# Another order of the banded attention rounds, and of the bias rows and merge tiles around them

## The edit

The dense stage starts with keys and values of the first two groups, and the four bias-row tiles stand between the later ones; these tiles swap their pairs of banks. In the banded rounds TensorE goes scores r, values r-1, fill r, and VectorE goes bias of r, copy of fill r, scaling r-2. A merge tile waits for the scaling of the rounds whose rows it reads in place of the last round, and ScalarE's gates wait for the last values, and from the second tile on for the last scaling.

```diff
-DENSE = ([("e", q) for q in range(4)] + [x for g in range(4) for x in (("ks", g), ("vs", g))]
+DENSE = ([("ks", 0), ("vs", 0), ("ks", 1), ("vs", 1), ("e", 0), ("e", 1), ("ks", 2), ("vs", 2), ("e", 2),
+          ("ks", 3), ("vs", 3), ("e", 3)]
          + [x for p in range(2) for x in (("hk", p), ("hv", p))]
          + [("qs", mcl, g) for mcl in range(4) for g in range(4)])
@@ TensorE, bias_table
-                bank(2 * (q % 2) + k, (a_dense, ("e", q)))
-                ins = mm(PS(2 * (q % 2) + k)[:, :], antiI, ebias[:, sel, h0 + 4 * k:h0 + 4 * k + 4, :])
+                bank(2 - 2 * (q % 2) + k, (a_dense, ("e", q)))
+                ins = mm(PS(2 - 2 * (q % 2) + k)[:, :], antiI, ebias[:, sel, h0 + 4 * k:h0 + 4 * k + 4, :])
@@ TensorE, banded rounds
         for r in range(33):
             if r < 32:
                 slide_scores(r)
-                slide_fill(r)
             if r >= 1:
                 slide_values(r - 1)
+            if r < 32:
+                slide_fill(r)
@@ TensorE, merge
-                pe.wait_ge(v_slide, "y", 31)
+                pe.wait_ge(v_slide, "y", 16 + 4 * g + 3)
@@ ScalarE, bias rows
-                b = 1024 * (q % 2)
+                b = 1024 - 1024 * (q % 2)
@@ ScalarE, merge
-        act.wait_ge(v_slide, "y", 31)
         it = 0
         for m in range(8):
             for g in range(4):
                 tb = it % 2
                 pbase = 4 * tb
+                if it == 0:
+                    act.wait_ge(p_slide, "v", 31)
+                elif it == 1:
+                    act.wait_ge(v_slide, "y", 31)
@@ VectorE, banded rounds
-        def slide_biased(r):
+        def slide_biased(r, sel):
             half = r // 16
-            for sel in range(2):
-                dve.wait_ge(a_slide, "p", r, sel)
-                dve.wait_ge(a_dense, "e", 3)
-                p = Ps[2 * (r % 2) + sel].rearrange("p a (c d) -> p a c d", d=128)
-                e = ebias[:, sel, :, :].rearrange("p (a c) d -> p a c d", a=2)[:, :, 4 * half:4 * half + 4, :]
-                tt(p, p, e, ALU.mult).then_inc(*v_slide.up("p", r, sel))
+            dve.wait_ge(a_slide, "p", r, sel)
+            dve.wait_ge(a_dense, "e", 3)
+            p = Ps[2 * (r % 2) + sel].rearrange("p a (c d) -> p a c d", d=128)
+            e = ebias[:, sel, :, :].rearrange("p (a c) d -> p a c d", a=2)[:, :, 4 * half:4 * half + 4, :]
+            tt(p, p, e, ALU.mult).then_inc(*v_slide.up("p", r, sel))
+        def slide_filled(r):
+            dve.wait_ge(p_slide, "fill", r)
+            if r < 16:
+                g = r // 4
+                cp(qsT[1][:, r % 4, 512 * g:512 * g + 512], PS(7)[:, :]).then_inc(*v_slide.up("fill", r))
+            else:
+                cp(graw[:, r - 16, :], PS(7)[:, :]).then_inc(*v_slide.up("fill", r))
+
         for r in range(34):
+            if r < 32:
+                slide_biased(r, 0)
+                slide_biased(r, 1)
+                slide_filled(r)
             if r >= 2:
                 slide_scaled(r - 2)
-            if r < 32:
-                dve.wait_ge(p_slide, "fill", r)
-                if r < 16:
-                    g = r // 4
-                    cp(qsT[1][:, r % 4, 512 * g:512 * g + 512], PS(7)[:, :]).then_inc(*v_slide.up("fill", r))
-                else:
-                    cp(graw[:, r - 16, :], PS(7)[:, :]).then_inc(*v_slide.up("fill", r))
-            if r < 32:
-                slide_biased(r)
```

## The computation

```python
h = modulate(rmsnorm(x, g), sh1, sc1)
proj = h @ w_in                      # latent q/kv, banded q_s, k_s, v_s, gate logits gl_a, gl_b
y_mla = mla_attention(...)           # 8 heads, causal over 4096 tokens
# banded: blocks of 128 queries against the block before and their own; 16 query heads, 2 key heads
s = einsum(q_block, k_band) * 64**-0.5 + rel_bias[:, bucket(pos_q - pos_k)]
s = where(mask, s, -inf)
p = softmax(concat([s, sink]))[..., :-1]
y_swa = einsum(p, v_band)
merged = sigmoid(gl_a + b_a) * (y_mla @ w_o_mla) + sigmoid(gl_b + b_b) * (y_swa @ w_o_swa)
x = x + ga1 * (merged @ w_o)
x = x + ga2 * (square(relu(modulate(rmsnorm(x), sh2, sc2) @ w_ff1)) @ w_ff2)
return rmsnorm(x, g_final)
```

## Where the time went without the edit

| | |
|---|---|
| time, three runs | 1337.39 us median (1334.51 to 1484.48) |
| profiled execution | 1332.87 us, span 1331.3 us on the slowest core |
| TensorE busy | 1202.7 us, 90% of the span |
| VectorE / ScalarE busy | 646.1 us / 648.1 us, 49% each |
| TensorE share of the chain that ended last | 79% |
| stretch 455 to 472 us | TensorE busy 12.12 of 17, granted clock 0.80 |
| stretch 525 to 637 us (banded rounds) | TensorE busy 99.40 of 112, ScalarE 86.91, VectorE 73.52, clock 1.00 |
| stretch 637 to 652 us | TensorE busy 11.63 of 15 |

### One profiled run, no edit

How to read it: one execution, slowest core, us unless ns; L and a number is a source line. 1 busy time by engine, 2 the same in 40 slices (tenths; PEclk the granted TensorE clock), 3 DMA queues, 4 the chain that set the end, 5 groups by cost and what they waited for, 6 DMA issues and landing times.

```text
span 1331.3 us, 19018 instructions; the slowest of 8 cores (1329.2 to 1331.3 us)
## 1 busy us (share of the span) xinstructions
PE 1202.7 (90%) x6552; PEld 567.1 (43%) x6674; DVE 646.1 (49%) x888; ACT 648.1 (49%) x864; POOL 203.5 (15%) x174
## 2 busy tenths in 40 slices
PE   0568699899989899888899999999999999999997
PEld 0233344444444453333344444444444444444445
DVE  3256755556656333666522223764443443444357
ACT  2257698988988723777522223763013003102343
POOL 2010173510027102010342321000000000000000
PEclk9979899999999999999999999999999999999999
DMA  9992755222093303230453345493232206000015
GB/s 185 200 139 43 121 158 90 85 33 33 1 114 109 49 1 33 24 29 1 90 49 37 28 64 138 104 150 55 29 53 43 32 7 89 1 0 1 0 64 190
DMA packets 97371, 89.05 MB, mean 67 GB/s; under 512 B 37072, under 2 KB 82944, under 8 KB 97152
## 3 DMA queue, kind: packets, MB, share of 16 engines
q0 software_dynamic: 72672, 51.03, 29.7%
q1 hardware_dynamic: 24608, 36.80, 8.9%
HBM read 127.03 MB, written 8.41 MB: 102 GB/s over the span
## 4 chain that ended last, share of the span: by engine, by line
PE 79%; DVE 9%; issue 4%; ACT 3%; DMA 3%; another core or an unknown queue 0%; DVEq 0%; POOL 0%; ACTq 0%; POOLq 0%
PE psb L488 79%; DVE arena L1403 4%; ACT arena L931 3%; DMA arena<-xo 3%; DVE arena L1198 2%; DVE arena L1206 2%; DVE arena L1209 1%; DVE arena L1202 0%; DVEq L63 0%; POOL arena L1584 0%; DVE arena L1463 0%; ACTq L63 0%; DVEq L1794 0%; DVE arena L1335 0%
## 5 line engine op out<-in xcount | busy, mean ns | idle before, releaser
L488 PE MATMUL psb<-arena 128*128 128x512 bf16 (+7 forms) x6552 | 1202.7, 345 | 121.6 <-ACT arena L931 35.2
L488 PEld LDWEIGHTS psb<-arena 128*128 128x128 bf16 (+2 forms) x6674 | 567.1, 99 | 756.9 <-issue 219.6
L931 ACT ACTIVATE arena<-psb 128x1024 bf16<-128x1024 f32 (+5 forms) x567 | 449.7, 845 | 419.2 <-PE psb L488 412.6
L1198 DVE TENSOR_TENSOR arena<-psb,arena 128x512 f32<-128x512 f32 (+4 forms) x190 | 124.6, 657 | 215.9 <-PE psb L488 160.2
L1198 DVE TENSOR_TENSOR arena<-arena 128x512 bf16<-128x512 f32 (+4 forms) x215 | 149.0, 705 | 164.7 <-ACT arena L931 146.2
L1206 DVE SCALAR_TENSOR_TENSOR arena<-psb,arena 128x512 f32<-128x512 f32 (+1 forms) x168 | 121.8, 725 | 133.9 <-PE psb L488 133.6
L931 ACT ACTIVATE arena<-arena 128x512 f32<-128x512 f32 (+6 forms) x184 | 123.7, 694 | 104.0 <-DVE arena L1206 70.0
L931 ACT ACTIVATE arena<-psb,arena 128x512 f32<-128x512 f32 (+2 forms) x109 | 77.0, 709 | 144.6 <-PE psb L488 142.9
L1209 DVE CAST arena<-psb 64x512 bf16<-64x512 f32 (+1 forms) x134 | 92.1, 688 | 91.6 <-PE psb L488 90.3
L1403 DVE RECIPROCAL arena<-psb 64x512 f32<-64x512 f32 x20 | 67.1, 3355 | 27.7 <-PE psb L488 26.9
L1695 POOL TENSOR_TENSOR arena<-arena 128x512 bf16<-128x512 f32 x32 | 40.5, 1270 | 170.7 <-DVE arena L1198 170.7
(11 more groups left out here) (26 smaller groups left out, 57.7 us busy)
## 6 DMA issues: line engine op xcount, KB each, us to landing
arena<-w_ff POOLq DMA_DIRECT2D x16, 1024.0 KB, 14.4
arena<-ada_w POOLq DMA_DIRECT2D x12, 1024.0 KB, 14.3
arena<-xo SPq DMA_DIRECT2D x16, 512.0 KB, 4.2
arena<-xo SPq DMA_DIRECT2D x4, 2048.0 KB, 10.3
out<-arena SPq DMA_DIRECT2D x12, 512.0 KB, 2.8
arena<-xo POOLq DMA_DIRECT2D x4, 1024.0 KB, 34.3
arena<-xs POOLq DMA_DIRECT2D x4, 1024.0 KB, 36.8
arena<-xs SPq DMA_DIRECT2D x8, 512.0 KB, 4.4
```

What stands on the lines that cost most here:

```text
L488: return eng.matmul(out, lhsT=lhsT, rhs=rhs, start=start, stop=stop)
L931: return eng.activation(out=out, in_=in_, func=func, **kw)
L1198: return eng.tensor_tensor(out=out, in0=in0, in1=in1, op=op)
```

## Expected

It took the banded rounds as bound by a cycle through four engines, turned into another by the new order: 17 us lost there, less 7 and 1.5 gained, +8 on 1335 to 1337 us, so 1344 us; range 1337 to 1351.

## Timing with the edit

Run time went up by 0.72%.

| | before | after |
|---|---|---|
| time, median | 1336.22 us | 1345.24 us (1344.04 to 1346.28) |
| ratio after / before | | 1.0072, 95% interval 1.0052 to 1.0091 |
| span on core 6 of the profiled execution | 1331.3 us | 1342.1 us |
| core 6, from the modulation matmuls of the seventh latent head to the first banded scores | 520.99 - 438.30 = 82.69 us | 514.15 - 439.21 = 74.94 us |
| core 6, from the first banded scores to the last banded values | 641.10 - 520.99 = 120.11 us | 653.05 - 514.15 = 138.90 us |

The account below looks back on a forecast made before the run.

Parts of the forecast that it names:

- The main cause: Banded rounds: values, fill, fill copy and scaling run in series, about 4.3 us a round, +17 us over some 31 rounds.
- ScalarE is not on this chain: Banded rounds: ScalarE's work, about 3.1 us a round, stays hidden.
- the cycle of before: Banded rounds before the change: bound by four engines, not TensorE alone, 3.75 us a round against 3.43 without a wait.
- The length of a round: Banded rounds: values and fill 2.83, copy and scaling 1.30, handovers 0.14 and 0.1; about 4.35 us, taken as 4.3.
- the first weights of the values might load ahead: TensorE in a banded round: early weight loads bring the round from about 4.35 to 4.3 us.
- The handovers: Banded rounds: VectorE to TensorE 0.14 us, the other way put at 0.1 us.
- The rounds' sum: Banded rounds: some 31 rounds times 0.55 us give +17 us.
- The dense stage: Keys and values run while the last latent tiles are scaled; waits and slow stretch go, about 7 us gained.
- this slow stretch: Behind the dense stage's waits: 13 matmuls take 4.64 us where 2.8 would do at 0.213 each.
- The merge: The merge no longer waits 1.44 us for the last round; 1.5 us gained in the sum.
- The other side: Banded rounds: if scaling does not hold up the values, rounds fall to 3.4 us, kernel near 1317 us.

## Afterwards

### Why the prediction was right in sign and size, and where its terms missed

**The main cause, foreseen.** In a banded round TensorE does scores, values and a fill (matmuls of another projection); VectorE copies the fill out, and scales the values out of their bank. The prediction held that the new orders turn a round into one series: values, fill, copy of the fill, scaling, and then the next values, because the values reuse a bank that the scaling frees and the scaling now stands behind the copy on VectorE. The trace after shows that chain with a wait of 1.00 us of TensorE for the scaling ahead of the values: 29 waits and 29.1 us in the 32 rounds of one core, where 12.4 us of waits for the copy, in 20 places, stood before. ScalarE is not on this chain, as was foreseen. With the scaling alone put ahead of the copy, and all else of the change kept, the kernel took 1313.88 us against 1345.24 us, and the rounds 107.9 us against 138.90 us. So this one edge of the order costs some 31 us, and turns a gain of 1.7% over the kernel before into a loss of 0.7%. With TensorE's order alone put back it took 1318.33 us. So the loss needs both: a scaling behind the copy, and values that follow the fill with only the scores between. TensorE's new order with VectorE's order of before was not run.

**Not foreseen: VectorE's new order alone is a gain.** With both orders of the rounds put back the kernel took 1329.17 us, with TensorE's alone 1318.33 us, 10.8 us less; TensorE's waits for the copy fell from 11.1 to 3.2 us on one core. The prediction called the cycle of before one of four engines. The chain of before names three, TensorE, ScalarE and VectorE, and its last steps are a copy behind a scaling that waited for ScalarE (of L931 the last exponential and the inverse of the sums, L1198 the scaling, L1209 the copy):

```profile
546.55 3.43 PE psb L488 x20
...
550.98 1.55 ACT arena L931 x2
...
552.63 0.06 DVE arena L1198
552.69 0.55 issue
553.24 0.69 DVE arena L1209
553.93 0.14 issue
554.06 3.43 PE psb L488 x20
```

So the kernel before shows the same pattern the other way round: the copy stands behind the scaling, and TensorE waits for the copy. VectorE's new order also moves the bias products, and what each move gains was not run apart.

The Trainium skill, page "Perfetto Trace Analysis", section "Optimizing Tensor Performance", says that independent groups of matmuls should rotate through different PSUM banks, so that the evacuation of one overlaps the next. The trace agrees, with a condition: the values do rotate through two banks, yet TensorE waited 1.00 us in 29 of 32 rounds while the bank's reader was queued behind a copy of another bank, and ran without that wait once the reader stood ahead of it.

**The length of a round, under-sized.** The prediction put a round at 4.3 us. Its terms add up to 4.37, which it wrote as about 4.35, and it took some more off because the first weights of the values might load ahead. A round is 4.43 us. The weights do not load ahead of the wait: they start at 549.25, 0.03 us before their matmul at 549.28, after 1.47 us without a load. The trace of before had it already, at a fill that waits for a copy:

```profile
546.52 1.42 PEld L488 LDWEIGHTS psb<-arena 128*128 128x128 bf16 x8 [1.21 <-issue]
546.55 3.41 PE L488 MATMUL psb<-arena 128*128 128x512 bf16 x20 [0.74 <-DVE arena L1209]
```

Values and fill are 2.90 us, not 2.83: the prediction took off 0.60 for the scores, the length of four matmuls that stood alone, where in a run of 20 they add 3.43 - 2.90 = 0.53. The handovers, 0.10 and 0.14, and the 1.30 us of copy and scaling (1.29) held.

**The rounds' sum, close because two misses partly cancel.** The loss in the rounds was put at 31 of them times 0.55, +17 us; measured are 138.90 - 120.11 = +18.8. The steady difference is larger, 4.43 less 3.75, but it counts less often: 29 times, which makes 19.7 us. The rest of the stretch, its first 10.46 us, runs without that wait and is 0.9 us shorter than what 29 rounds of 3.75 us leave of the stretch before. The whole, +8 foreseen and +9.0 measured between the medians, is also close in part by luck: the rounds cost 1.8 us more than foreseen, and the two gains, below, were a little larger too on most cores.

**The dense stage, right in mechanism and near in size.** About 7 us were expected; measured, from the modulation matmuls of the seventh latent head to the first banded scores, are 7.75 us on core 6 and 7.01 to 8.40 over the eight cores. With the dense order alone put back that stretch was 6.35 to 7.95 us longer again. Before, TensorE stood 4.03 us while the last latent tiles were scaled out of the banks that the bias rows took, and 0.79 us for an exponential (0.41 on five of the eight cores). Behind that wait the granted clock was 0.50, the lower of the two levels, from 465.33 to 471.46 us: the weights of the first key matmuls, each 512 columns wide, were loaded every 0.42 to 0.43 us (timeline, weight loads, before):

```profile
468.48 0.15 PEld L488 LDWEIGHTS psb<-arena 128*128 128x128 bf16 x1 [0.28 <-issue]
468.90 0.15 PEld L488 LDWEIGHTS psb<-arena 128*128 128x128 bf16 x1 [0.28 <-issue]
469.33 0.15 PEld L488 LDWEIGHTS psb<-arena 128*128 128x128 bf16 x1 [0.28 <-issue]
```

The Trainium skill, page "TensorE: Matmul & The Clock Gate", Part 1, gives 426.7 ns from start to start for 512 columns at 1.2 GHz; the trace agrees with its 0.42 to 0.43 us. After the change TensorE is busy 16.81 of 17 us there at a granted clock of 1.00, against 12.04 us at 0.86. The prediction priced this slow stretch as 13 matmuls of 512 columns in 4.64 us; nine are that wide, from 467.56 to 471.46 us, and the others narrower. An estimate from these nine, half of 3.90 us, saves 1.95 us, near the 1.84 us counted.

**The merge.** 1.5 us were expected for the wait of the merge on the last round's scaling; between the last values and the end 1.15 us came off on core 6, and 1.15 to 2.62 over the eight cores.

**The other side.** A kernel whose values the scaling does not hold up was priced at 1317 us, from rounds at TensorE's own 3.4 us. The order with the scaling ahead of the copy is that kernel: rounds of 3.39 to 3.41 us and 1313.88 us. The price was good to some 3 us. The change did not reach it because its scaling does hold up the values.

### What to carry to other kernels

When an order is changed on two engines at once, write down the loop that it closes: for each bank or buffer, its writer, its reader, and what stands ahead of the reader in the reader's own queue. Here a reader that was ready (its input was done at 546.19 us) stood behind a copy that could not start before 547.85 us, and the bank's next writer waited for both; moving that one instruction up was worth 31 us, more than three times the change's two gains together on core 6, 7.75 and 1.15 us. Look at a slow loop the same way before changing it: of the two orders changed here, one alone would have been a gain. Work that needs no result of the last tiles was well placed at the dense stage's start: it filled a wait of 4.03 us, and the granted clock there stayed at 1.00.

### What was not expected of the hardware

A wait of 1.00 us in each of 29 rounds of 4.43 us cost TensorE no clock: the granted clock is 1.00 over the 138.90 us of the rounds, at 106.66 us of busy time. Such a round is its matmuls and the wait, 3.43 + 1.00 us.
